# One weight load moved ahead of four others, router products grouped, one multiply and one output store moved

**Profiler page.** One profiled execution on the slowest core, in us unless ns is written; L12 is line 12 of the kernel. 1 busy time (PEld: TensorE's weight loads), 2 busy tenths in 40 slices (PEclk: granted clock), 3 DMA queues, 4 the chain that ended last, 5 costly groups with the idle time before them and its releaser, 6 DMA issues.

```text
span 1272.9 us, 14180 instructions
## 1 busy us (share of the span) xinstructions
PE 1157.7 (91%) x5573; PEld 688.9 (54%) x5573; DVE 511.8 (40%) x722; ACT 374.2 (29%) x530; POOL 43.8 (3%) x80
## 2 busy tenths in 40 slices
PE   5778899999999999999999999999798989888784
PEld 2235666776776667678887784544233334333231
DVE  0022455545533445546465646125132323323046
ACT  3222424433432333334445534222011111201013
POOL 0030000010000400000000000000000000000000
PEclk9778999999999999999999999899999999999998
DMA  9999898799765989886575559999999999999997
GB/s 379 403 347 389 299 341 294 277 323 327 259 246 177 310 325 329 299 299 196 184 243 190 175 193 376 387 422 420 421 422 420 421 421 421 422 421 421 421 407 304
DMA packets 105905, 424.22 MB, mean 333 GB/s; under 512 B 8696, under 2 KB 8872, under 8 KB 72944
## 3 DMA queue, kind: packets, MB, share of 16 engines
q1 hardware_dynamic: 101136, 410.54, 84.1%
q0 software_dynamic: 4112, 12.19, 3.0%
q10 hardware_dynamic: 592, 0.59, 0.1%
HBM read 419.34 MB, written 3.95 MB: 333 GB/s over the span
## 4 chain that ended last, share of the span: by engine, by line
PE 67%; DMA 28%; SPq 2%; issue 1%; DVE 1%; ACT 1%; POOL 0%; DVEq 0%; ACTq 0%
PE bank L693 14%; PE bank L695 13%; PE bank L694 13%; PE bank L1060 10%; DMA mraw<-in_w_exp_up 10%; DMA raw<-in_w_ada 8%; DMA mraw<-in_w_exp_down 7%; PE bank L675 4%; PE bank L1090 3%; DMA mraw<-in_w_exp_gate 2%; PE bank L1001 2%; PE bank L659 1%; DMA cst<-in_cache_v_ctx 1%; PE bank L839 1%; PE bank L1128 1%
## 5 line engine op out<-in xcount | busy, mean ns | idle before, releaser
L1560 DVE TENSOR_TENSOR w_lo<-raw,w_hi 128x1024 fp32r<-128x1024 f32 x192 | 234.0, 1225 | 274.0 <-ACT w_hi L1218 273.6
L1218 ACT ACTIVATE w_hi<-raw 128x1024 fp32r<-128x1024 f32 x192 | 202.3, 1058 | 315.9 <-PE bank L695 240.5
L1060 PE MATMUL bank<-mraw,xg 128*64 128x512 f32 x1024 | 233.5, 600 | 23.0 <-DMA mraw<-in_w_exp_gate 12.7
L693 PE MATMUL bank<-w_hi,h_hi 128*128 128x512 f32 x512 | 210.9, 412 | 3.9 <-DVE w_lo L1560 3.9
L694 PE MATMUL bank<-w_lo,h_hi 128*128 128x512 f32 x512 | 201.5, 394 | 0.0
L695 PE MATMUL bank<-w_hi,h_lo 128*128 128x512 f32 x512 | 201.3, 393 | 0.0
L1060 PEld LDWEIGHTS bank<-mraw,xg 128*64 128x64 f32 x1024 | 76.4, 137 | 156.0 <-issue 154.6
L1090 PE MATMUL bank<-mraw,hidT 128*64 128x512 f32 x448 | 101.4, 596 | 26.1 <-DMA mraw<-in_w_exp_down 26.1
L693 PEld LDWEIGHTS bank<-w_hi,h_hi 128*128 128x128 f32 x512 | 97.4, 190 | 49.2 <-issue 30.8
L695 PEld LDWEIGHTS bank<-w_hi,h_lo 128*128 128x128 f32 x512 | 97.3, 190 | 21.5
L694 PEld LDWEIGHTS bank<-w_lo,h_hi 128*128 128x128 f32 x512 | 97.6, 191 | 19.5 <-issue 1.0
(11 more groups left out here) (254 smaller groups left out, 1061.7 us busy)
## 6 DMA issues: line engine op xcount, KB each, us to landing
mraw<-in_w_exp_gate SPq DMA_DIRECT2D x66, 1024.0 KB, 13.5
mraw<-in_w_exp_up SPq DMA_DIRECT2D x66, 1024.0 KB, 13.6
raw<-in_w_in SPq DMA_DIRECT2D x64, 1024.0 KB, 5.6
raw<-in_w_ada SPq DMA_DIRECT2D x64, 1024.0 KB, 7.4
mraw<-in_w_exp_down SPq DMA_DIRECT2D x64, 1024.0 KB, 13.6
raw<-in_w_ada SPq DMA_DIRECT2D x64, 512.0 KB, 8.4
raw<-in_w_out SPq DMA_DIRECT2D x16, 1024.0 KB, 5.0
raw<-in_w_na_o SPq DMA_DIRECT2D x8, 1024.0 KB, 5.3
```

What stands on the lines that cost most here:

```text
L693: nc.tensor.matmul(o, hi[:, k, s], wh, start=k == 0, stop=False)
L1060: last = nc.tensor.matmul(out[x * CAP:(x + 1) * CAP], xg[:, q * LOAD_K + kk, e * CAP:(e + 1) * CAP], mraw[:, slot, kk * COL:(kk + 1) * COL ...
L1218: nc.scalar.activation(w_hi[:, u % AHEAD], r, ACT.Copy).then_inc(hi_ready, 1)
L1560: v.tensor_tensor(w_lo[:, u % AHEAD], r, w_hi[:, u % AHEAD].bitcast(F32), ALU.subtract).then_inc(raw_done[n % RAW], 4)
```

**Old kernel.**

- time, median of 3 runs: 1273.45 us (1273.15 to 1274.67)
- profiled execution: its time, its span: 1274.67 us, 1272.9 us
- TensorE (PE) busy: 1157.7 us, 91%
- VectorE (DVE) busy: 511.8 us, 40%
- ScalarE (ACT) busy: 374.2 us, 29%
- DMA: 424.22 MB, mean 333 GB/s
- chain that ended last: PE 67%, DMA 28%, SyncE's queue 2%
- rate in the slices of the second part: 376, 387, then 420 to 422 GB/s up to the last two slices

**Reference program.**

```python
def _hier_moe(h, w_rg, b_rg, w_re, b_re, w_g, w_u, w_d):
    t = h.reshape(-1, D_MODEL)                       # D_MODEL = 2048
    lg = (t @ w_rg + b_rg).astype(jnp.float32)       # 4 groups
    lf = (t @ w_re + b_re)...                        # 4 experts in each group, top 2 of the best group
    ...
    for e in range(N_EXPERTS):                       # 16 experts, hidden width 512
        hid = jax.nn.silu(t @ w_g[e]) * (t @ w_u[e])
        y = y + comb[:, e:e + 1] * (hid @ w_d[e])
    return y.reshape(shp)

# around it, for both streams
xp = xp + ga1c * _merge(...)
h2 = _modulate(xp, norm2_g[l], sh2c, sc2c)
xp = xp + ga2c * _hier_moe(h2, ...)
y_prompt = _rmsnorm(xp, final_norm_g)
```

**Change tried.** Four things move, and none is added or removed. Load 95 of `w_ada` is issued ahead of the first four expert loads and not behind them. The first four groups of router products (`router(0, ..)` and `router(1, ..)`) stand together behind one dense unit, where they stood between units. VectorE's `hidden` of the last pair stands behind the last `add` of the pair before, and not ahead of it. The first half of the context output is stored from ScalarE's queue right behind the operation that makes it, and not from SyncE's.

```diff
@@ sync
-            for a in range(96 - LATE_ADA, 95):
+            for a in range(96 - LATE_ADA, 96):
                 ada_super_load(a)
...
             for n in (0, 2, 1, 3):
                 sp.wait_ge(unit_used, 2 * L_ALL - 2 + n % 2 * 2)
                 expert_load(n, (gate_v, up_v)[n // 2], n % 2, 0)
-            ada_super_load(95)
             for n in range(RAW):
                 sp.wait_ge(raw_done[n], 8 * (RING_LOADS // RAW))
...
-            sp.wait_ge(y_ready_act, 1)
-            sp.dma_start(y_v[0][:, 0:2 * COL], x1[:, 0, 0:2 * COL]).then_inc(out_sent, 16)
             for s in range(NS):
                 sp.wait_ge(y_ready, s + 1)
                 sp.dma_start(y_v[s][:, 2 * COL:4 * COL], x1[:, s, 2 * COL:4 * COL]).then_inc(out_sent, 16)
@@ tensor
-                if l == L_ALL - 3:
-                    router(0, 0)
-                if l == L_ALL - 2:
-                    router(1, 0)
...
                 unit(l, 1)
...
-                if l == L_ALL - 3:
-                    router(0, 1)
                 if l == L_ALL - 2:
-                    router(1, 1)
+                    for n in range(2):
+                        for s in range(NS):
+                            router(n, s)
@@ scalar
             for s in range(NS):
                 nc.scalar.activation(x1[:, s, 0:2 * COL], yv[:, s, 0:2 * COL], ACT.Copy, scale=rms[:, 10 + s:11 + s]
                                      ).then_inc(y_ready_act, 1)
-            act.wait_ge(y_ready_act, NS)
-            act.dma_start(y_v[1][:, 0:2 * COL], x1[:, 1, 0:2 * COL]).then_inc(out_sent, 16)
+                act.wait_ge(y_ready_act, s + 1)
+                act.dma_start(y_v[s][:, 0:2 * COL], x1[:, s, 0:2 * COL]).then_inc(out_sent, 16)
@@ vector
                     add(i, 2)
-                    if j == PAIRS - 1:
-                        hidden(j)
                     add(i, 3)
                     next_group(j, 6)
...
                     outputs(i - 1, i)
+                hidden(PAIRS - 1)
                 last_outputs()
```

**After the run.** Change in run time: +0.56%.

The changed kernel takes 1279.47 us (median of 5 runs, 1277.90 to 1287.22) against 1273.45 us. The ratio is 1.0056, 95% interval 1.0037 to 1.0077: slower, clear of the noise. Over all 15 runs on record the median is 1280.43 us, 7.0 us above, which is about what the ratio says. The profiled execution of the changed kernel took 1283.02 us (span 1281.2 us), longer than its median, so its rows may show more loss than the typical run has.

A forecast was written before the change was run, and what follows sets the result against it. The expert stage was taken as bound by DMA from about 820 us to the end; 1.5 us at the stream and 1.7 us in the last pair made 3.2 us slower, 1276.6 us, between 1274.2 and 1279.0 us.

The forecast's parts named there:

- the hand-over to the experts: From 764.58 us load 95 and the expert loads queue in the DMA stream; about 1.5 us remain as loss.
- The late `hidden`: In the last pair, `hidden` waits for the last `add`, 3.4 us later; about 1.7 us remain as loss.
- The router products: The router products only change places: nothing, within 0.3 us.
- The stream's loss: The expert loads' DMA stream falls back, and an old gap is filled; about 1.5 us remain.
- falling back: Load 95 ahead of the expert loads sets the DMA stream back by 4.4 us at the fifth expert load.
- the gap in the old stream: Before 817.46 us the old stream ran dry, 2.8 us lacking at 307 GB/s; the later stream fills this.
- the DMA waits behind it: Waits of 1.0 us in the following down quarter and 0.6 us in the third absorb 1.6 us of `hidden`'s delay.
- The stores: The output stores share the same DMA at the end: nothing, within 0.3 us.

The follow-up runs named there:

- the fill: Five products that nothing reads ahead of the last transposes, added to the changed kernel (1280.85 us) or to the kernel before with only `hidden` moved (1274.37 us).

**Why the prediction had two of the causes and missed the size.**

**What was right.** The prediction said slower, from two places, and both are the main cause of the outcome. First, load 95 waits for a buffer that load 91 holds, so issuing it earlier in the program does not start it earlier, and it holds up four expert loads behind it: the first went out at 766.48 us and not 754.10 us. The expert stage is bound by DMA (420 to 422 GB/s), so the stream's late start stays until the end. Second, `hidden` of the last pair waits for the last `add`, 3.36 us longer than before (3.4 us were forecast), on the chain that sets the end. Timed apart, the kernel with everything changed but `hidden` was 0.29% slower than the kernel before, and the one with `hidden` moved alone 0.20%; the whole change was 0.56% slower, about 7 us by the ratio.

**What failed: a cost put at nothing, and the size.** The forecast was 3.2 us, 1.5 us at the hand-over to the experts and 1.7 us in the last pair, with a range up to 1279.0 us; the median came out at 1279.47 us. What the timed runs show is that the hand-over was priced too low: everything but `hidden` cost 3.7 us, 2.0 to 5.5 us by the interval. The late `hidden` alone cost 2.5 us, and its interval of 0.5 to 4.5 us holds the 1.7 us; that it was priced too low rests on the traces. The terms counted TensorE's work at its old durations, and the clock did not hold.

- *The router products were said to change places for nothing.* 32 products of 20 columns now stand in a row. In the changed kernel the granted clock fell behind them to 0.50, and the dense products after them took 0.63 us and not 0.39 us. So the dense layers ended 1.5 us later, and with them came load 91's product, load 95 and all the expert loads. With the router products alone put back, the clock stayed at 1.00 and the loads went out 1.54 us earlier. All four profiled executions with the products in a row show the fall to 0.50 there, the four with them apart stay at 1.00. Nor is the 1.5 us an accident of single traces: where load 95 keeps its old place it went out 22.64 us from the landmark (the conversion of `w_hi` at 741.9 us, ahead of all that the change touches) in all three traces with the products apart, and 24.18 us in the one with them in a row.
- *The stream's loss was put at 1.5 us: 4.4 us of falling back, less 2.8 us that the gap in the old stream gives back.* An estimate from the bytes that the windows show since that landmark, at 421 GB/s, tells the two apart. With the router products alone put back the stream stood 4.5 us behind the kernel before ahead of the gap, and 2.0 us behind it after the gap. So the falling back was right, and the gap gave back some 2.5 us. In the changed kernel it was 6.1 and 3.6 us: the rest came with the router products. The old gap itself was in part chance: in the two profiled executions with only `hidden` moved (one with five products added behind it), where the products of the slot weights took 3.73 us and not 5.06 us, the stream came out of it 0.5 and 1.2 us ahead of the profiled kernel before. Against those the loss at the hand-over is 4.1 to 4.8 us.
- *The late `hidden` was put at 1.7 us, after the DMA waits behind it absorb 1.6 us.* In the traces this holds only at full clock. Waiting for `hidden`, TensorE idled 3.17 us, the clock fell to 0.50, and the next two down quarters took 10.04 us and not 7.3 us. From the last gate-and-up quarter to the end the profiled execution lost 4.4 us. It is the largest of four such traces: the other three, with parts of the change put back or left out, have 8.45 to 8.86 us for the two quarters and lose 2.8 to 3.7 us. With five unread products in the idle time the quarters took 7.09 us and the loss in the trace was 1.5 us, close to the forecast.

The sum is a little short by its own rows, too: 3.4 less 1.6 is 1.8 us and not 1.7, and 10 us at 307 of 421 GB/s lack 2.7 us and not 2.8. Made from these, it is 3.5 us.

The Trainium skill says of TensorE's clock, in "TensorE: Matmul & The Clock Gate", Part 1, that "the default state is throttled, and activity releases the throttle", with 1.2 GHz and 2.4 GHz as the two levels. The trace agrees for the last pair: 0.00 us busy from 1240 to 1242 us, then a granted clock of 0.50, which is the 1.2 GHz level, from 1244 to 1248 us. At the grouped router products the trace counts no idle time: TensorE was busy 2.00 of 2.00 us from 752 to 754 us, and so during the fall from 754 to 758 us.

**The stores were right.** From the first output store to the end there were 7.0 us before (1265.88 to 1272.9 us) and 7.0 us after (1274.21 to 1281.2 us), and from the start of the last down quarter 19.9 us in both (from 1253.01 and 1261.34 us).

**What stays open.** How much of the late `hidden` is the clock in a typical run. On the kernel before, the fill took the ratio from 1.0020 to 1.0004, with overlapping intervals; in the changed kernel it gave 1.0063 against 1.0056, no gain, though the profiled execution had its quarters at full clock. The clock granted over the whole span goes the same way: on the kernel before, the runs with the late `hidden` average 0.9748 without the fill and 0.9775 with it; in the changed kernel the averages are 0.9733 and 0.9737. Why the clock rose in the one and not in the other is not known. The shares of load 95 and of the router products in the 0.29% are also not separated by the timed runs: putting back the one or the other lowered the ratio by 0.15% and 0.17%, both within the intervals. There the split of some 2 us for load 95 and 1.5 us for the router products rests on the traces.

**What to carry to other kernels.**

On an in-order queue, ask of each load what it waits for before moving it up: a load whose buffer comes free late holds back everything behind it, and in a DMA-bound stage that is lost for good. When a change makes TensorE wait on the chain that sets the end, or gathers its small products into one block, price the work behind it at half clock too, and look at the granted clock of those windows first. Slack in the DMA waits behind a delay is no cushion if the work behind it then runs at half speed.

**What the runs showed of the hardware.**

The clock fell while TensorE was counted busy. Between 756 and 758 us the changed kernel shows 2.00 of 2.00 us busy and a clock of 0.50, right behind 32 products of 20 columns in a row (from 751.20 us). The kernel before runs the same products eight at a time between dense ones, and its clock was 1.00 from 740 to 800 us. With load 95 put back, DMA moved 406 GB/s during the fall, and it came all the same. So the profile's busy share did not tell that the clock would hold.

Five products that nothing reads (3.12 us) kept the clock at full speed over a wait of 3.2 us: the two quarters behind them took 7.09 us in both traces, against 8.45 to 10.04 us in four without them. In the timed runs the gain showed in one kernel of two, and there the intervals overlap.

The same kernel's runs differ by some us, and the longer ones mostly show a lower clock: of the 15 runs of the changed kernel the shortest (1277.90 us) was granted 0.976 over its span, the longest (1287.22 us) 0.968. The clock also falls at other points from trace to trace: the unchanged products of the slot weights took 5.06 us in one profiled execution, 4.76 us in another and 3.73 us in six. A difference of 1.5 us between two single traces is not yet an effect of the change, unless further traces bear it out.
